# Expert queries of the sample group: the token tile as stationary operand, the weight pieces streamed over four column groups

### What is the reference?

```python
def peer_ffn(h, w_q, sub_keys, u_tab, v_tab):
    q = (xb @ w_q).reshape(PEER_BLOCK, PEER_HEADS, 2, PEER_HALF)      # 8 heads, 2 halves of 128
    s = jnp.einsum('nhcd,ckd->nhck', q, sub_keys)                     # 128 sub-keys per half
    s1, i1 = lax.top_k(s[:, :, 0], PEER_TOPK)                         # 16 of each half
    s2, i2 = lax.top_k(s[:, :, 1], PEER_TOPK)
    cand, cid = s1[..., :, None] + s2[..., None, :], i1[..., :, None] * N_KEYS + i2[..., None, :]
    top, pos = lax.top_k(cand, PEER_TOPK)                             # 16 of 256 pairs
    eid, g = jnp.take_along_axis(cid, pos, axis=-1), jax.nn.softmax(top, axis=-1)
    act = jax.nn.gelu(jnp.einsum('nhed,nd->nhe', u_tab[eid], xb))
    return jnp.einsum('nhe,nhed->nd', g * act, v_tab[eid])            # all in float32
```

### What was edited?

For the sample group alone, the 32 tokens become the stationary operand (32 columns) and the weight chunk moves (128 columns). Four half heads make a batch: they take the four column groups, so that their result stands as 4 x 32 rows in one bank. ScalarE copies the batch once, one transpose turns it, ScalarE copies that, and four matmuls with the sub-keys follow. A batch is issued at every fourth query step, the transpose one step later and the sub-key matmuls two steps later. The prompt tiles keep their path.

```diff
--- before.py
+++ after.py
@@ -1229,6 +1229,7 @@
     kv_slot = lambda n: kv2 if n % 3 == 2 else kvr[:, n % 3, :, :]
     key_slot = lambda b: kxa[:, b, :, :] if b < NB // 2 else kxb[:, b - NB // 2, :, :]
     z_ga, t_ga, b_ht, b_ev, b_mul = (sem(f"{k}") for k in ("z_ga", "t_ga", "b_ht", "b_ev", "b_mul"))
+    s_qr, s_qt, s_qc = (sem(k) for k in ("s_qr", "s_qt", "s_qc"))
     b_sp = [sem(f"b_sp{i}") for i in range(3)]
     z_v, u_bc, u_gd, u_sel = (sem(k) for k in ("z_v", "u_bc", "u_gd", "u_sel"))
     seqsel = qT[:, :, :].rearrange("p a b -> p (a b)")
@@ -1704,8 +1705,37 @@
                     last = nc.tensor.transpose(SPAN(4, P * k, P * k + r), h2[0:r, P * k:P * k + P], ident[0:r, 0:r])
                 last.then_inc(u_tr, 1)
 
+            def sample_query(n):
+                g = n // 4
+                if n % 4 == 3:
+                    if g == 0:
+                        pe.wait_ge(u_h2T, TILES + 1)
+                    elif g >= 2:
+                        pe.wait_ge(s_qc, g - 1)
+                    w = [chunk_in(("query", TILES, 4 * g + i)) for i in range(4)]
+                    for k in range(KD):
+                        for i in range(4):
+                            mm = nc.tensor.matmul(PS[ST * i:ST * i + ST, 512 * (g % 2):512 * (g % 2) + P], h2T[:, k, 0:ST], w[i][:, k, :],
+                                                  start=k == 0, stop=k == KD - 1)
+                            if k == KD - 1:
+                                mm.then_inc(w_use, 1)
+                elif n % 4 == 0 and g:
+                    pe.wait_ge(s_qr, g)
+                    nc.tensor.transpose(bank((g - 1) % 2, P, P, 256), qT[:, 0, :], ident[:, :]).then_inc(s_qt, 1)
+                elif n % 4 == 1 and g:
+                    pe.wait_ge(s_qc, g)
+                    for i in range(4):
+                        m = 4 * (g - 1) + i
+                        lo = 512 * 2 + PK * (2 * ((m // 2) % 2) + m % 2)
+                        row = ST * ((m // 2) // 2)
+                        last = nc.tensor.matmul(PS[row:row + ST, lo:lo + PK], qT[:, 1, ST * i:ST * i + ST], skT[:, m % 2, :], start=True, stop=True)
+                    last.then_inc(u_s, 1)
+
             def query(t, n):
                 r = rowsof(t)
+                if t == TILES:
+                    sample_query(n)
+                    return
                 if n < 2 * PH:
                     if n == 0:
                         pe.wait_ge(u_h2T, t + 1)
@@ -1722,14 +1752,9 @@
                     pe.wait_ge(e_ir, 1)
                 if 0 <= m < 2 * PH:
                     pe.wait_ge(u_qc, 2 * PH * t + m + 1)
-                    if t < TILES:
-                        if m >= 2:
-                            pe.wait_ge(u_sc, 2 * PH * t + m - 1)
-                        nc.tensor.matmul(bank(2 + m % 2, PK), qT[:, m % 2, :], skT[:, m % 2, :], start=True, stop=True).then_inc(u_s, 1)
-                    else:
-                        g, slot = (m // 2) // 2, 2 * ((m // 2) % 2) + m % 2
-                        nc.tensor.matmul(PS[ST * g:ST * g + ST, 512 * 2 + PK * slot:512 * 2 + PK * slot + PK], qT[:, m % 2, 0:ST],
-                                         skT[:, m % 2, :], start=True, stop=True).then_inc(u_s, 1)
+                    if m >= 2:
+                        pe.wait_ge(u_sc, 2 * PH * t + m - 1)
+                    nc.tensor.matmul(bank(2 + m % 2, PK), qT[:, m % 2, :], skT[:, m % 2, :], start=True, stop=True).then_inc(u_s, 1)
 
             def index_keys(b):
                 if b == 0:
@@ -1903,22 +1928,36 @@
                     act.wait_ge(t_pv, n - 1)
                 nc.scalar.activation(pT[:, n % 2, 0:widths[t]], bank(2 + n % 2, widths[t]), ACT.Copy).then_inc(t_pT, 1)
 
+            def sample_query(n):
+                g = n // 4
+                if n % 4 == 3:
+                    act.wait_ge(w_use, use_at[("query", TILES, n)] + 1)
+                    nc.scalar.activation(qT[:, 0, :], bank(g % 2, P), ACT.Copy).then_inc(s_qr, 1)
+                elif n % 4 == 0 and g:
+                    act.wait_ge(s_qt, g)
+                    if g >= 2:
+                        act.wait_ge(u_s, 2 * PH * TILES + g - 1)
+                    nc.scalar.activation(qT[:, 1, :], bank((g - 1) % 2, P, P, 256), ACT.Copy).then_inc(s_qc, 1)
+                elif n == 2 * PH + 1:
+                    act.wait_ge(u_s, 2 * PH * TILES + 4)
+                    nc.scalar.activation(s_smp[:, :, :], bank(2).rearrange("p (s k) -> p s k", k=PK), ACT.Copy).then_inc(u_sc, 1)
+
             def query(t, n):
                 r = rowsof(t)
+                if t == TILES:
+                    sample_query(n)
+                    return
                 if n < 2 * PH:
                     act.wait_ge(w_use, use_at[("query", t, n)] + 1)
                     if n >= 2:
                         act.wait_ge(u_s, 2 * PH * t + n - 1)
                     nc.scalar.activation(qT[:, n % 2, 0:r], bank(n % 2, r), ACT.Copy).then_inc(u_qc, 1)
                 m = n - 1
-                if 0 <= m < 2 * PH and t < TILES:
+                if 0 <= m < 2 * PH:
                     act.wait_ge(u_s, 2 * PH * t + m + 1)
                     if m >= 2:
                         act.wait_ge(u_top, 2 * PH * t + m - 1)
                     nc.scalar.activation(s_r[:, m % 2, :], bank(2 + m % 2, PK), ACT.Copy).then_inc(u_sc, 1)
-                if n == 2 * PH and t == TILES:
-                    act.wait_ge(u_s, 2 * PH * (t + 1))
-                    nc.scalar.activation(s_smp[:, :, :], bank(2).rearrange("p (s k) -> p s k", k=PK), ACT.Copy).then_inc(u_sc, 1)
 
             def late(d):
                 e, i = d // 2, d % 2
```

### What did one profiled run look like?

The page is one execution under the profiler, slowest core; times in us unless marked ns, Lnnn a source line. Parts: engine busy times, 40 slices in busy tenths (PEclk is TensorE's granted clock), DMA queues, the critical chain, the costliest instruction groups (busy, mean ns, idle before and its releaser), DMA issues. The chain is left out here.

```text
span 2445.7 us, 26920 instructions
## 1 busy us (share of the span) xinstructions
PE 1745.2 (71%) x8567; PEld 987.1 (40%) x8567; DVE 1456.4 (60%) x2987; ACT 674.6 (28%) x2064; POOL 611.6 (25%) x577
## 2 busy tenths in 40 slices
PE   5999999588999467575687546476354657879655
PEld 2878535366464235332445313234010214637211
DVE  1000115348765658989389888479837996353664
ACT  1010003212656433335143325222221113121231
POOL 0000001001223232223333224243433233332341
PEclk8999999679989688657878659678565676575567
DMA  9257618558988899779999788999999999999797
GB/s 326 107 184 265 211 34 245 161 179 292 403 324 343 307 419 391 303 297 379 416 421 387 292 345 321 368 422 421 374 327 422 398 382 405 395 419 365 312 418 285
DMA packets 207246, 798.82 MB, mean 327 GB/s; under 512 B 24185, under 2 KB 88537, under 8 KB 134146
## 3 DMA queue, kind: packets, MB, share of 16 engines
q0 software_dynamic: 81408, 589.61, 60.2%
q1 hardware_dynamic: 115922, 187.06, 21.9%
q10 hardware_dynamic: 9776, 20.43, 2.7%
HBM read 770.48 MB, written 28.63 MB: 327 GB/s over the span
## 5 line engine op out<-in xcount | busy, mean ns | idle before, releaser
L1550 POOL DMA_INDIRECT uv<-in_peer_uv,eidr x512 | 552.5, 1079 | 1406.4 <-PE PS L1584 1108.3
L2076 DVE CUSTOM_DVE_ANT_0 uv<-uv,h2r 128x1024 f32<-128x1024 f32 x544 | 666.7, 1225 | 350.4 <-DMA uv<-in_peer_uv,eidr 275.4
L1584 PE MATMUL PS<-uv,dg 128*32 128x512 f32 x2176 | 467.5, 842 | 438.3 <-ACT dg L1889 416.8
L1584 PEld LDWEIGHTS PS<-uv,dg 128*32 128x32 f32 x2176 | 87.0, 126 | 669.0 <-ACT dg L1889 568.0
L1877 ACT ACTIVATE acts<-dots 128x2 f32<-128x2 f32 x272 | 55.1, 203 | 969.6 <-DVE dots L2076 966.9
L1716 PEld LDWEIGHTS PS<-h2T,wr 128*128 128x128 f32 x1280 | 197.4, 244 | 63.6 <-issue 43.5
L1716 PE MATMUL PS<-h2T,wr 128*128 128x128 f32 (+1 forms) x1280 | 209.2, 329 | 1.1 <-ACT h2T L2005 1.1
L1633 PE MATMUL PS<-htb,wr 128*128 128x416 f32 x384 | 147.0, 539 | 6.8 <-DMA wr<-in_w_late 6.8
L468 PE MATMUL PS<-hT,wb 128*128 128x272 f32 (+1 forms) x608 | 144.2, 399 | 2.9 <-PEq L136 2.9
L1889 ACT ACTIVATE dg<-fold,wts 128x32 f32<-128x32 f32 x544 | 141.0, 305 | 0.0
L468 PEld LDWEIGHTS PS<-hT,wb 128*128 128x128 f32 (+1 forms) x608 | 115.2, 191 | 34.5 <-issue 9.0
(11 more groups left out here) (383 smaller groups left out, 2178.8 us busy)
## 6 DMA issues: line engine op xcount, KB each, us to landing
wr<-in_w_oq SPq DMA_DIRECT2D x120, 512.0 KB, 9.0
wb<-in_w_in SPq DMA_DIRECT2D x15, 2048.0 KB, 10.2
w_ada_p<-in_w_ada POOLq DMA_DIRECT2D x16, 1024.0 KB, 8.1
wr<-in_w_late SPq DMA_DIRECT2D x24, 512.0 KB, 8.6
w_ada_b<-in_w_ada SPq DMA_DIRECT2D x8, 1024.0 KB, 22.4
h2r<-h_d ACTq DMA_DIRECT2D x32, 256.0 KB, 12.0
uv<-in_peer_uv,eidr POOLq DMA_INDIRECT x512, 11.9
kvr<-in_cache_kt SPq DMA_DIRECT2D x48, 128.0 KB, 10.1
```

The costliest lines, as they stand in the source:

```text
L1550: nc.gpsimd.indirect_dma_start(out=uv[j % RING][:, :], out_offset=None, in_=table, in_offset=bass.IndirectOffsetOnAxis(ids, 0)).then_inc(e ...
L1584: mm = nc.tensor.matmul(PS[row:row + ST, at:at + 512], dg[:, j % DR, :], uv[j % RING][:, D + 512 * half:D + 512 * half + 512], start=m == ...
L2076: c.step(nc.vector.tensor_tensor_reduce(out=uv[j % RING][:, 0:D], in0=uv[j % RING][:, 0:D], in1=h2r[:, q // HT % 2, g % 2, :], scale=1.0, ...
```

### How long did it take before?

| | |
|---|---|
| median of 3 runs | 2448.88 us (2444.82 to 2448.97) |
| profiled execution | 2447.48 us, span 2445.7 us |
| PE busy | 1745.2 us (71%) |
| PEld (weight loads) busy | 987.1 us (40%) |
| DVE busy | 1456.4 us (60%) |
| ACT, POOL busy | 674.6 us (28%), 611.6 us (25%) |
| DMA | 798.82 MB, mean 327 GB/s; the gathers 60.2% of 16 engines' span |
| median from issue to landing | 9.0 us for a weight chunk, 11.9 us for a gather |

### What was predicted before the run?

TensorE was taken to bound the sample group's stretch, and gathers the program before and behind it. Recovering 11.8 us of idle DMA time plus perhaps 1 to 4 us in the search gave 2448.9 - 13 = 2436 us, range 2427 to 2444.

### Did it help?

Run time went down by 0.92%.

The changed kernel took 2419.01 us (median of 4 runs, 2416.33 to 2430.14) against 2447.68 us (median of 4 runs) for the kernel before: a ratio of 0.9908, 95% interval 0.9879 to 0.9936. Measured again later, it took 2426.15 us (6 runs, 2420.70 to 2433.20) against 2442.87 us (13 runs): 0.9930, interval 0.9908 to 0.9952. So it is faster by 17 to 29 us in the two medians, more than the 13 us forecast. The profiled run took 2420.23 us, its span is 2418.4 us.

What follows compares the result with a forecast made beforehand.

Steps and rivals of the forecast that it cites:

- That TensorE bound the stretch and the gathers would bind it afterwards: Sample group's expert queries: TensorE, busy 10.00 of every 10 us, bounds the stretch; after the change DMA bounds it.
- TensorE's time for a batch: Sample group's stretch: a batch of four chunks estimated at 5 us, up to 7, against 14.5 us before.
- What is won is the idle DMA time, 11.8 us, and 1 to 4 us in the search: Stretch's idle DMA time, 11.8 us, is won, perhaps 1 to 4 us more while the search runs.
- The way to a slower kernel, four chunks wanted of a ring of six: Later batches: two chunks asked for late land after 12 us; groups last 24 us against 19.9, giving 2461 us.
- That the transposes and copies are off the path: Sample group's stretch: the four transposes and the copies behind them are off the path; no size given.

### Why the kernel got faster, and why by more than forecast

**The main cause.** The stretch of the sample group's expert queries runs from the copy that makes its h2T to the first search instruction on its scores. There TensorE's time per weight chunk set the pace of the whole loop: 3.62 us a chunk, TensorE busy for all of 82.1 us. Gathers waited, up to 7.8 us each, for value matmuls queued behind the queries, and in the second half of the stretch the DMA engines moved 255 GB/s instead of 419. The change brings four chunks from 14.5 us to 2.8 to 3.6 us, and the stretch to 63.2 and 64.0 us in two traces. With nothing changed in the kernel before but three quarters of these matmuls left out, the stretch took 63.3 us and the kernel 2422.9 us against 2442.7: TensorE's time is the cause. Behind the stretch all traced kernels took 162.9 to 165.0 us, so what is won there is kept.

**That TensorE bound the stretch and the gathers would bind it afterwards: right.** After the change the DMA share is full throughout. With TensorE's batches of four chunks cut further, to about 1 us, the stretch still took 63.3 us. The Trainium skill, "TensorEngine Tiling (Array Packing)", section "When to Use Tiling", lists just this swap with fourfold column tiling where the moving operand has 32 columns. The traces agree that it is faster: 14.5 us became 2.8 to 3.6 us. They also show that the gain at a given clock is the overlap of the four groups, for which the swap makes room, and not the swap itself: at a granted 0.50 the matmul records start 0.213 us apart both in the kernel before and with the swap kept and the groups run one after another, while a batch with the groups overlapping took 3.64 us. The kernel with serial groups was saved by the clock, which rose to 1.00 within each batch: its batches took 6.8 to 7.8 us, and the stretch was only about 3 us longer.

**TensorE's time for a batch: right in kind, too high.** Forecast were 5 us, up to 7, scaled from the value matmuls of a beat, which were put at 2.6 us at half clock; the trace before has 2.14 us for such a group of eight records at 0.50, and a quarter of it eight times is 4.3 us. Measured were 2.8 to 3.6 us. It did not matter, since the DMA engines were the limit either way.

**What is won is the idle DMA time, 11.8 us, and 1 to 4 us in the search: this is the step that failed, mis-sized.** The sum took 13 us for both; the two measured 14.5 and 4.2 us. I had added up idle shares over the last 43 us of the stretch. The DMA lines for the whole stretch, before and then after, tell more:

```profile
DMA packets 4672, 27.68 MB, mean 337 GB/s; under 512 B 580, under 2 KB 580, under 8 KB 2012
```
```profile
DMA packets 4406, 25.81 MB, mean 408 GB/s; under 512 B 543, under 2 KB 543, under 8 KB 1975
```

At 422 GB/s, which slices with full engines show, 27.68 MB need 65.6 us of the 82.1, so 16.5 us were lost; 25.81 MB need 61.2 us of 63.2, so 2.0 us are. That is 14.5 us. In the 24 us of search the rate rose from 292 to 366 GB/s, 1.8 MB more or 4.2 us. The sum, 18.7 us, is what was measured from the start of the stretch to the last store: 246.5 and 245.8 us before, 227.2 and 227.9 us after, 17.9 to 19.3 us less. Counting the bytes moved in the trace before against the full rate gives 16.5 us for the stretch instead of 11.8, and with the 1 to 4 us for the search 2428 to 2431 us. Counting idle shares missed the time in which the engines are marked busy at a lower rate: from 2246 to 2256 us the share was 0.98 and the rate 318 GB/s.

**The rest of the first measurement: chance, and not forecast.** The first pair of medians, 2447.7 and 2419.0 us, differs by 28.7 us. Of the 27.3 us between the two spans, 7.9 us arose before the stretch, most of it where TensorE's granted clock fell to 0.50 for more than ten microseconds near 690 us. Traced again, the kernel before kept its clock there and reached the stretch at 2189.0 us, as the changed kernel had the first time, and the changed kernel had the dip and reached it at 2195.0 us. Over eight traces of both kernels and their variants the four with the dip reached the stretch at 2195.0 to 2201.5 us, the four without it at 2188.9 to 2192.8 us. In the later comparison, with more runs, the medians differ by 16.7 us.

**The way to a slower kernel, four chunks wanted of a ring of six: real, but hidden.** I had put a landing of 12 us behind 12 us of work and got 24 us a group. From the end of a batch to the start of the next it did take 11.6 to 16.4 us in two traces, and TensorE waited 17.1 and 22.2 us for chunks in all, but with batches of 2.8 to 3.6 us, and the other work done inside the wait, the batches follow each other in 14.8 to 20.0 us, about the time that the DMA traffic needs. The margin is small: with each batch issued twice, 2.1 to 3.1 us longer, the stretch took 72.2 us and the kernel 2436.8 us.

**That the transposes and copies are off the path: right as far as seen.** The sub-key matmuls waited up to 3.9 us for the second copy, inside time that the DMA engines filled.

### What carries over to other kernels?

Where few tokens meet wide weights, make the tokens the stationary operand and run the pieces in column groups side by side: it is the overlap that pays, since at the same granted clock the swapped matmuls started no closer together (0.213 us either way). Price the recovered time of a stretch that becomes DMA-bound by bytes against the full rate, the phase behind it included, and not by idle shares. When taking ring buffers several at a time, add the batch's own length to the reload time before calling the waits hidden; with serial groups, which gave each buffer back as soon as its piece was done, the next batch began 8.1 to 10.2 us after the last one's end, and batches of 7 to 8 us cost only some 3 us (no run changed the return of the buffers alone). And take a second trace of the same kernel before explaining a lead that arises before the first changed instruction.

### What did the runs show of the hardware that was not expected?

- A fully busy TensorE stayed at half clock: with 128 stationary and 32 moving columns it was busy for all 82.1 us of the stretch at a granted 0.50 (1.2 GHz). With the operands swapped and the groups one after another, a batch that followed a wait of 6.70 us for chunks had 0.50 in its first 3.2 us and 1.00 in the rest. Why the one rose and the other did not stays open.
- At a granted 0.50 these float32 records start 0.213 us apart with 128 stationary and 32 moving columns, and just so with 32 stationary and 128 moving ones; at 1.00 the latter start 0.109 us apart.
- The same program may or may not get a dip to about 0.50 near 690 us: four of eight traces have it (0.50 to 0.59 in the slice of 690 to 700 us), among them one of two of each kernel.
- While 0.52 MB of replicated token rows were loaded on queue q10, all queues slowed down together: the DMA engines were busy 102% of 16 engines' span and moved 325 GB/s instead of 420. The DMA view of the changed kernel, 2220 to 2229 us:

```profile
DMA packets 623, 2.92 MB, mean 325 GB/s; under 512 B 104, under 2 KB 104, under 8 KB 429
...
q0 software_dynamic: 216, 1.59, 55.6%
q1 hardware_dynamic: 215, 0.81, 27.6%
q10 hardware_dynamic: 192, 0.52, 18.7%
```

The gathers on q0 took 55.6% of 9 us for 1.59 MB, against 74.0% of 30 us for 9.31 MB in the trace before from 2206 to 2236 us: about 1.3 times as long per byte. Why was not tried.
